# One generator per token tile for the gated-linear-attention stage of a hybrid decoder layer, with two sets of tile buffers

## The chip, the cores and the metric

The kernel runs on the 8 cores of one Trainium2 chip. Each core computes one prompt sequence of 2048 tokens and 16 sample sequences of 8 tokens, with no exchange between the cores. The metric is device time in microseconds (us) of the slowest core. TensorE (PE) multiplies matrices into PSUM banks, VectorE (DVE) and ScalarE (ACT) work element by element, GpSimd (POOL) is nearly unused here, and SyncE (SP) issues most transfers. Each engine runs its own list of instructions, with waits between the lists.

## The reference

```
h = rms_norm(x, g_pre_mix);  proj = h @ w_in          # -> q, k, v, g, gk_lr, u
lg = log_sigmoid(gk_lr @ w_gk2 + b_gk) / 16           # the gate of the GLA heads
# GLA, 4 heads, dk 64, dv 128, chunk 64, per chunk:
b = cumsum(lg);  q_dec = q*exp(b);  k_inv = k*exp(-b);  k_end = k*exp(b_last - b)
o = tril(q_dec @ k_inv.T) @ v + q_dec @ S
S = exp(b_last)*S + k_end.T @ v
o_gla = rms_norm(o) * silu(g)
# S5: 32 groups of 16 channels, each a 64-wide complex diagonal state
h_t = A*h_(t-1) + B u_t;  y = Re(C h) + D u;  y5 = rms_norm(glu(gelu(y)))
x = x + rms_norm(concat(o_gla, y5) @ w_o)
x = x + rms_norm((silu(h2 @ w_gate) * (h2 @ w_up)) @ w_down)     # h2 = rms_norm(x)
```

Outputs are the prompt and sample activations and the new GLA and S5 states of both. 16 meta tokens run ahead of the prompt.

## The kernel before, in words

The kernel has a set-up part, a mixing part over ten blocks, a barrier, and a feed-forward part. The blocks are one of 16 meta tokens, one of the 128 sample tokens, and eight prompt blocks of 256 tokens, that is of two tiles of 128 tokens each (called T0 and T1 here). Each block passes through these stages:

- Stage A (`stageA`, L667) loads the block's rows, normalises and transposes them, and projects q, k, u, the gate and the Silu branch. It runs one block ahead: while block n is in stages B and D, stage A works on block n+1. It has 15 steps for a prompt block.
- Stage C (L815) puts the S5 inputs into the tile HL.
- Stage B (`stageB`, L701) is the GLA. For each tile in turn it makes k and v (16 matmuls, L718 and L721), the gate `spt` (Exp and Ln), `kend` (L731), the decayed q and k (`qd` L745, `ki` L748), the scores `attT` (L753), and then for each of two chunks a state step: a matmul with the state copy `Sgb`, a masked `kendm` (L767), a product into PSUM, and four updates of `Sg` on DVE (L773), followed by the copy of `Sg` into `Sgb` (L776). A tail normalises the output (Square, Sqrt, a reciprocal of 512 columns at L807) and writes `mixT`. The buffers `vb`, `spt`, `qd` and so on exist once; the output sums up in bank 7.
- Stage D (`stageD`, L853) is the S5 scan, all on DVE: first 8 steps of 5 operations, then 8 groups of 5 operations, 80 in all. In the second part a small ACT copy closes each group and the next group waits for it. A cast to `Hpb` ends the stage.
- Stage E (L894) is the S5 output: 168 small matmuls that need `Hpb`, then GELU, GLU and norm. Stage F (L936) multiplies by w_o, adds the residual and stores.

The order of the work is written by Python generators. `merge` (L977) goes round and round: in each round it lets stage B run to its next `yield`, then stage D three yields, then stage A one. What is called a round below is one such turn. Stage B yields 15 times per tile, since it yields after each of the four updates of `Sg` (L775), so a prompt block's stage B has 30 rounds, stage D 27 and stage A 15. The engines then run their lists strictly as written. Waits are derived from named buffers: an instruction waits for the last writer of what it reads, and for the readers of what it overwrites.

In the sample block stage B has 16 state steps, each with its own state loaded (`S0`, L783) and stored (`S1`, L797) on the SP queue. PSUM banks 0 to 6 are given out in turn by `pbank` (L222), in the feed-forward part too.

Of the kernel before, what the change touches and what calls it, by code (L numbers as in the profile page):

```python
# [8 lines left out]
F32 = mybir.dt.float32  # L9
BF16 = mybir.dt.bfloat16  # L10
I32 = mybir.dt.int32
AF = mybir.ActivationFunctionType
ALU = mybir.AluOpType
# [169 lines left out]
def build_nc():  # L183
# [38 lines left out]
    def pbank():  # L222
        i = bank_rr[0] % 7
        bank_rr[0] += 1
        return banks[i][:, :], bank_bufs[i]
# [367 lines left out]
    vb = AR.alloc([512], BF16); b_vb = Buf("vb")  # L593
    spt = AR.alloc([256], F32); b_spt = Buf("spt")
    ebt = AR.alloc([4, 128], F32, parts=64); b_ebt = Buf("ebt")
    enbt = AR.alloc([4, 128], F32, parts=64); b_enbt = Buf("enbt")
    qd = AR.alloc([4, 128], BF16, parts=64); b_qd = Buf("qd")
    ki = AR.alloc([4, 128], BF16, parts=64); b_ki = Buf("ki")
    eet = AR.alloc([256], F32); b_eet = Buf("eet")
    kend = AR.alloc([256], BF16); b_kend = Buf("kend")  # L600
    kendm = [AR.alloc([256], BF16) for _ in range(2)]; b_kendm = [Buf("kendm0"), Buf("kendm1")]
    ebl = AR.alloc([4, 16], F32, parts=64); b_ebl = Buf("ebl")
    attT = AR.alloc([4, 128], BF16); b_attT = Buf("attT")
    osq = AR.alloc([4, 128], BF16); b_osq = Buf("osq")
# [11 lines left out]
    scP = AR.alloc([16, 16, 2], F32); scQ = AR.alloc([16, 16, 2], F32); b_sc = Buf("sc")  # L616
    h0in = yy.rearrange("p a b c -> p (a b c)")[0:16, :]; b_h0in = Buf("h0in")
# [83 lines left out]
    def stageB(b):  # L701
# [4 lines left out]
        col = 0  # L706
        for ti, (src, ntok) in enumerate(b.tiles):
            c0 = col
            col += ntok
            if kind == "sample":  # L710
                chunks = [(8 * i, 8 * i + 8) for i in range(16)]
            elif kind == "meta":
                chunks = [(0, 16)]
            else:
                chunks = [(0, 64), (64, 128)]
# [453 lines left out]
```

How the kernel before makes its waits and increments, by code:

```python
                def body(eng):  # L132
                    for (waits, fn, inc) in self.ops[ename]:
                        for (k, v) in waits:
                            eng.wait_ge(sems[k], v)
                        if fn is not None:
                            ins = fn(eng)
                            ins.then_inc(sems[inc[0]], inc[1])
```

## Time and profile before

| | |
|---|---|
| median of 2 runs | 2300.01 us (2299.16 to 2300.86) |
| profiled execution | 2298.53 us, span 2297.0 us, slowest core 7 |
| busy, share of the span | PE 1285.1 us (56%), DVE 781.3 (34%), ACT 675.7 (29%), POOL 53.4 (2%) |
| set-up and meta block | 0 to about 310 us |
| sample block | about 310 to 550 us |
| eight prompt blocks | about 550 to 1660 us, 139.9 us each, the last about 125 |
| feed-forward part | 1660 to 2297 us |

The page's slices show PE at 3 to 7 tenths in the mixing part and at 7 to 9 tenths behind it. No engine is full in the mixing part; what sets its time is a chain of waits. The rows below give the start of an instruction or a run of like instructions, how long it was, and in square brackets how long the engine had been idle before it and what released it.

### The profile page before, as it was taken

To read this page: it belongs to the slowest core of one execution; us is meant where nothing else is said; L and a number is where in the kernel's file an instruction comes from. 1 tells how busy PE (TensorE), PEld (TensorE's weight loads), DVE (VectorE), ACT (ScalarE), POOL (GpSimd) and SP (SyncE) were. 2 spreads that over 40 slices of the span, in tenths; PEclk is the share of its full clock that TensorE was granted. 3 is DMA by queue.
4 is the path that set the end of the run, shared out by engine and by line. 5 is a ranking of instruction groups with operands and counts; after the bars stand their busy time and mean duration, and the time that the engine had idled before them with its cause. 6 is when DMAs were issued, how large, how long until landed. Compare 5 with 4: busy or idle time off the path is not lost.

```text
span 2297.0 us, 26084 instructions; the slowest of 8 cores (2277.3 to 2297.0 us)
## 1 busy us (share of the span) xinstructions
PE 1285.1 (56%) x8808; PEld 783.7 (34%) x8808; DVE 781.3 (34%) x1669; ACT 675.7 (29%) x1296; POOL 53.4 (2%) x146
## 2 busy tenths in 40 slices
PE   0003555116557465663755647453349779797996
PEld 0003444114435233442433425331214334343444
DVE  0054201113534536444463544546312221313122
ACT  0210213113434234252333424332231323214122
POOL 0220000100000000000000000000000000000000
PEclk9999956555667666776666667665669989898998
DMA  0520795411001010100101001010163301203011
GB/s 17 168 74 0 88 121 89 82 33 49 1 1 56 1 56 1 38 18 0 56 1 46 10 1 56 1 37 1 57 190 114 120 28 37 74 1 110 1 39 45
DMA packets 42533, 110.03 MB, mean 48 GB/s; under 512 B 10121, under 2 KB 18674, under 8 KB 40450
## 3 DMA queue, kind: packets, MB, share of 16 engines
q1 hardware_dynamic: 38098, 90.80, 12.7%
q0 software_dynamic: 1472, 17.30, 6.2%
q8 instruction: 72, 1.18, 0.2%
q10 hardware_dynamic: 2832, 0.26, 0.1%
q14 instruction: 59, 0.48, 0.1%
HBM read 105.31 MB, written 37.63 MB: 62 GB/s over the span
## 4 chain that ended last, share of the span: by engine, by line
PE 47%; DMA 15%; ACT 14%; DVE 14%; issue 9%; DVEq 1%; SPq 1%; ACTq 0%; POOL 0%; POOLq 0%
PE bank L241 42%; DVE arena L256 8%; PE bank L239 5%; ACT arena L253 5%; ACT arena L268 4%; DMA arena<-wd_bf 3%; DVE arena L264 3%; DMA arena<-sgla 2%; DMA arena<-wu_bf 2%; ACT L253 2%; DVE arena L260 2%; DMA arena<-xp 2%; DMA arena<-w_in 1%; DMA arena<-s_c_re 1%; DMA arena<-s_c_im 1%
## 5 line engine op out<-in xcount | busy, mean ns | idle before, releaser
L241 PE MATMUL bank<-arena 128*128 128x512 bf16 (+13 forms) x7036 | 1143.4, 329 | 819.8 <-DVE arena L256 183.1
L241 PEld LDWEIGHTS bank<-arena 128*128 128x128 bf16 (+7 forms) x7036 | 689.1, 124 | 1265.9 <-issue 957.3
L256 DVE TENSOR_TENSOR arena<-arena 128x256 f32<-128x256 f32 (+7 forms) x824 | 356.2, 436 | 357.6 <-ACT arena L253 257.5
L253 ACT ACTIVATE arena<-bank 128x512 f32<-128x512 f32 (+7 forms) x355 | 171.0, 487 | 521.0 <-PE bank L241 505.4
L239 PE MATMUL bank<-arena 128*64 128x64 bf16 (+6 forms) x1772 | 145.1, 274 | 178.8 <-ACT arena L268 168.5
L239 PEld LDWEIGHTS bank<-arena 128*64 128x64 bf16 (+2 forms) x1772 | 95.0, 125 | 233.6 <-issue 221.3
L253 ACT ACTIVATE arena<-arena 128x1 f32<-128x1 f32 (+7 forms) x188 | 100.1, 533 | 251.1 <-DVE arena L264 107.5
L256 DVE TENSOR_TENSOR arena<-arena,bank 128x512 bf16<-128x512 f32 (+1 forms) x110 | 66.8, 608 | 282.8 <-PE bank L241 248.1
L264 DVE SCALAR_TENSOR_TENSOR arena<-arena,bank 64x128 f32<-64x128 f32 (+2 forms) x232 | 82.5, 356 | 209.8 <-PE bank L241 160.1
L253 ACT ACT_TABLE_LOAD x85 | 109.1, 1283 | 88.1 <-PE bank L241 58.4
L268 ACT CAST arena<-bank 64x256 bf16<-64x256 f32 (+7 forms) x166 | 70.1, 422 | 146.5 <-PE bank L241 144.5
L268 ACT CAST arena<-arena 64x512 bf16<-64x512 f32 (+3 forms) x75 | 61.6, 831 | 148.3 <-DMA arena<-sgla 93.9
L807 DVE RECIPROCAL arena<-arena 128x512 f32<-128x512 f32 x17 | 57.0, 3353 | 93.1 <-ACT arena L253 93.1
L260 DVE TENSOR_SCALAR arena<-bank,arena 128x128 bf16<-128x128 f32 (+2 forms) x108 | 38.9, 361 | 93.3 <-ACT arena L1068 59.2
L256 DVE TENSOR_TENSOR arena<-bank,arena 128x256 bf16<-128x256 f32 (+3 forms) x52 | 31.0, 597 | 110.3 <-ACT arena L253 70.9
L264 DVE SCALAR_TENSOR_TENSOR arena<-arena 64x512 bf16<-64x512 bf16 (+3 forms) x74 | 42.7, 577 | 73.1 <-ACT arena L253 67.9
L268 ACT COPY arena<-bank 128x256 f32<-128x256 f32 (+6 forms) x58 | 29.0, 501 | 106.9 <-DVE arena L269 73.3
L268 ACT COPY arena<-arena 128x32 f32<-128x32 f32 x74 | 16.0, 217 | 138.4 <-DVE arena L256 137.6
L269 DVE COPY arena<-bank 128x256 f32<-128x256 f32 (+5 forms) x51 | 24.6, 485 | 93.8 <-PE bank L241 74.8
L264 DVE SCALAR_TENSOR_TENSOR arena<-bank,arena 128x512 f32<-128x512 f32 x68 | 51.0, 751 | 7.6 <-DVE arena L1102 0.5
L260 DVE TENSOR_SCALAR arena<-arena 128x256 f32<-128x256 f32 (+6 forms) x35 | 15.8, 452 | 93.4 <-DMA arena<-w_in 90.5
L1068 ACT ACTIVATE arena<-bank,arena 128x128 bf16<-128x128 f32 x68 | 24.9, 366 | 47.0 <-DVE arena L260 47.0
(29 smaller groups left out, 212.7 us busy)
## 6 DMA issues: line engine op xcount, KB each, us to landing
arena<-x_scratch SPq DMA_DIRECT2D x34, 512.0 KB, 4.0
arena<-xp SPq DMA_DIRECT2D x32, 512.0 KB, 4.3
x_scratch<-arena SPq DMA_DIRECT2D x17, 512.0 KB, 2.9
arena<-w_in SPq DMA_DIRECT2D x8, 1032.0 KB, 8.3
yp<-arena SPq DMA_DIRECT2D x16, 512.0 KB, 2.9
wg_bf<-w_gate POOLq DMA_DIRECT2D x8, 704.0 KB, 12.9
wu_bf<-w_up POOLq DMA_DIRECT2D x8, 704.0 KB, 12.7
wd_bf<-w_down POOLq DMA_DIRECT2D x22, 256.0 KB, 4.2
```

What stands on the lines that cost most here:

```text
L239: ins = e.matmul(o, lhsT=l, rhs=r, start=st, stop=sp_, skip_group_check=True)
L241: ins = e.matmul(o, lhsT=l, rhs=r, start=st, stop=sp_)
L253: return S.op("act", lambda e: e.activation(out, in_, func, **kw), reads, writes)
L256: return S.op(eng, lambda e: e.tensor_tensor(out, a, b, op), reads, writes)
L260: return S.op(eng, lambda e: e.tensor_scalar(out, a, s1, None, op0), reads, writes)
L264: return S.op(eng, lambda e: e.scalar_tensor_tensor(out, in0, sc, in1, op0, op1), reads, writes)
L268: return S.op("act", lambda e: e.copy(out, in_), reads, writes)
L269: return S.op(eng, lambda e: e.tensor_copy(out, in_), reads, writes)
L807: S.op("dve", lambda e, o=rst[:, :, 0:ntok]: e.reciprocal(o, o), [b_rst], [b_rst])
L1068: m_=gpf_col[:, kt_:kt_ + 1]: e.mul(o, i_, m_), [bb_, b_gcol], [b_h2T])
```

## The change

The buffers of a tile are made twice (`tbs`), and each tile of a block gets a generator of its own, `stageB_tile`. `merge` takes turns between T0, T1, stage D (three yields) and stage A (one yield). A shared counter `sync["done"]` holds T1 back before its state steps until T0's state steps have been written out. The yield after each update of `Sg` becomes one yield after all four. The second output sum takes bank 6, so `pbank` deals out six banks, everywhere. To make room, the sample block's state buffers are laid over `tA`, `y5gb` and `tB`: `S0` has two halves under one name, `S0b` and `S1` exist once.

```diff
     def pbank():
-        i = bank_rr[0] % 7
+        i = bank_rr[0] % 6
...
-    vb = AR.alloc([512], BF16); b_vb = Buf("vb")
-    spt = AR.alloc([256], F32); b_spt = Buf("spt")
...
+    for k_ in range(2):
+        t_ = TB()
+        t_.vb = AR.alloc([512], BF16); t_.b_vb = Buf("vb%d" % k_)
+        t_.spt = AR.alloc([256], F32); t_.b_spt = Buf("spt%d" % k_)
...
+        t_.obank = 7 - k_
+        tbs.append(t_)
...
+    S0 = [tAf64[:, 0:512].rearrange("p (a b) -> p a b", a=4), tAf64[:, 512:1024].rearrange("p (a b) -> p a b", a=4)]
+    b_S0 = [b_tA, b_tA]
...
+    S1 = [S1x, S1x]; b_S1 = [b_y5gb, b_y5gb]
...
+    S0b = [S0bx, S0bx]; b_S0b = [b_tB, b_tB]
...
-    def stageB(b):
+    def stageB_tile(b, ti, sync):
...
+        tb = tbs[ti % 2]
...
+        while sync["done"] < ti:
+            yield
...
+                for h in range(4):
+                    stt("dve", Sg[:, h, :], Sg[:, h, :], ebl[:, h, ci:ci + 1], bks[0:64, h * 128:(h + 1) * 128],
+                        ALU.mult, ALU.add, [b_Sg, b_ebl, bbs], [b_Sg])
                 yield
...
+        sync["done"] = ti + 1
+        if need_out:
...
-        gl = [(stageB(b), 1), (stageD(b), 3)]
+        sync = {"done": 0}
+        gl = [(stageB_tile(b, ti, sync), 1) for ti in range(len(b.tiles))] + [(stageD(b), 3)]
```

On DVE, at the start of a prompt block's stages B and D, stand before: T0's `kend` (the row that reads a bank, 128x256), a memset and three scan operations of stage D, T0's `qd` (64x512), six scan operations with `ki` among them, and T0's scores (128x512 out of a bank).

```order
L256 TENSOR_TENSOR arena<-bank1,arena 128x256
L272 MEMSET arena 128x8x32
L256 TENSOR_TENSOR arena<-arena 128x256
L256 TENSOR_TENSOR arena<-arena 128x128 x2
L264 SCALAR_TENSOR_TENSOR arena<-arena 64x512
L256 TENSOR_TENSOR arena<-arena 128x256
L256 TENSOR_TENSOR arena<-arena 128x8x32
L256 TENSOR_TENSOR arena<-arena 128x256
L256 TENSOR_TENSOR arena<-arena 64x512
L256 TENSOR_TENSOR arena<-arena 128x128 x2
L256 TENSOR_TENSOR arena<-arena 128x256
L256 TENSOR_TENSOR arena<-bank5,arena 128x512
```

After the change, the same place:

```order
L256 TENSOR_TENSOR arena<-bank3,arena 128x256
L256 TENSOR_TENSOR arena<-bank1,arena 128x256
L272 MEMSET arena 128x8x32
L256 TENSOR_TENSOR arena<-arena 128x256
L256 TENSOR_TENSOR arena<-arena 128x128 x2
L264 SCALAR_TENSOR_TENSOR arena<-arena 64x512 x2
L256 TENSOR_TENSOR arena<-arena 128x256
L256 TENSOR_TENSOR arena<-arena 128x8x32
L256 TENSOR_TENSOR arena<-arena 128x256
L256 TENSOR_TENSOR arena<-arena 64x512 x2
L256 TENSOR_TENSOR arena<-arena 128x128 x2
L256 TENSOR_TENSOR arena<-arena 128x256
```

T1's `kend`, `qd` and `ki` now stand in front of the scan operations of the same round.

On DVE, at the end of the same stages, stand before: T1's last state updates (64x128) between scan operations, the last two scan operations, the reciprocal and tail of T1 (L807, bank 7, 128x4x128), and the first result of stage E (128x256 out of a bank).

```order
L264 SCALAR_TENSOR_TENSOR arena<-arena,bank3 64x128
L256 TENSOR_TENSOR arena<-arena 128x128
L256 TENSOR_TENSOR arena<-arena 128x256 x2
L264 SCALAR_TENSOR_TENSOR arena<-arena,bank3 64x128
L256 TENSOR_TENSOR arena<-arena 128x256
L256 TENSOR_TENSOR arena<-arena 128x128 x2
L264 SCALAR_TENSOR_TENSOR arena<-arena,bank3 64x128
L256 TENSOR_TENSOR arena<-arena 128x256 x2
L807 RECIPROCAL arena<-arena 128x512
L256 TENSOR_TENSOR arena<-bank7,arena 128x512
L264 SCALAR_TENSOR_TENSOR arena<-arena 128x4x128
L264 SCALAR_TENSOR_TENSOR arena<-arena,bank5 128x256
```

After the change, from T1's last tail row (128x4x128) on; all rows behind it are scan operations:

```order
L264 SCALAR_TENSOR_TENSOR arena<-arena 128x4x128
L256 TENSOR_TENSOR arena<-arena 128x256
L256 TENSOR_TENSOR arena<-arena 128x128 x2
L256 TENSOR_TENSOR arena<-arena 128x256
L256 TENSOR_TENSOR arena<-arena 128x8x32
L256 TENSOR_TENSOR arena<-arena 128x256
L256 TENSOR_TENSOR arena<-arena 128x128 x2
L256 TENSOR_TENSOR arena<-arena 128x256
L256 TENSOR_TENSOR arena<-arena 128x8x32
L256 TENSOR_TENSOR arena<-arena 128x256
L256 TENSOR_TENSOR arena<-arena 128x128 x2
L256 TENSOR_TENSOR arena<-arena 128x256 x3
```

T1's tail has moved ahead of 50 of the 80 scan operations, and nothing else stands on DVE between it and stage E.

On PE, at the start of a prompt block, stand before: T0's k, v, gate and reverse sum (the first four rows), the eight transposes of the next block's first tile (two rows 128x128 x4), T0's sums of the gate (64x2, 64x128), the transposes of the next block's second tile, and the next block's gate projection (16x256).

```order
L241 MATMUL bank6<-arena 128x256 x8
L241 MATMUL bank0<-arena 128x512 x8
L241 MATMUL bank1<-arena 128x256
L241 MATMUL bank2<-arena 128x256
L241 MATMUL bank3<-arena 128x128 x4
L241 MATMUL bank4<-arena 128x128 x4
L241 MATMUL bank5<-arena 64x2 x4
L241 MATMUL bank6<-arena 64x128 x4
L241 MATMUL bank0<-arena 128x128 x4
L241 MATMUL bank1<-arena 128x128 x4
L241 MATMUL bank2<-arena 16x256 x8
```

After the change:

```order
L241 MATMUL bank5<-arena 128x256 x8
L241 MATMUL bank0<-arena 128x512 x8
L241 MATMUL bank1<-arena 128x256
L241 MATMUL bank2<-arena 128x256
L241 MATMUL bank3<-arena 128x256 x8
L241 MATMUL bank4<-arena 128x512 x8
L241 MATMUL bank5<-arena 128x256
L241 MATMUL bank0<-arena 128x256
L241 MATMUL bank1<-arena 128x128 x4
L241 MATMUL bank2<-arena 128x128 x4
L241 MATMUL bank3<-arena 64x2 x4
L241 MATMUL bank4<-arena 64x128 x4
```

T1's k, v, gate and reverse sum (rows five to eight) now come ahead of the transposes and of T0's next rows.

## Rows read from the trace of the kernel before

**Rows 1.** Busy time by stretch: us, per engine, granted clock, DMA share, GB/s

```profile
972.00:1112.00 140.00, 80.53 (x629) 54.34 (x628) 64.53 (x138) 51.99 (x99) 0.00 (x0) 0.67 0.07 23
1532.00:1660.00 128.00, 51.17 (x352) 29.55 (x352) 64.43 (x139) 35.49 (x65) 0.00 (x0) 0.63 0.07 23
```

**Rows 2.** The same view, from first kend to last scan operation, of two prompt blocks

```profile
981.66:1053.82 72.16, 37.79 (x256) 28.27 (x256) 41.54 (x108) 29.51 (x63) 0.00 (x0) 0.64 0.03 8
1541.64:1597.41 55.77, 15.41 (x100) 9.99 (x99) 41.41 (x108) 12.81 (x28) 0.00 (x0) 0.59 0.00 1
```

**Rows 3.** Timeline of DVE, rounds 1 to 5 of a prompt block: start, us, instruction, idle before

```profile
981.66 0.43 DVE L256 TENSOR_TENSOR arena<-bank,arena 128x256 bf16<-128x256 f32 x1 [5.75 <-ACT arena L253]
989.33 0.69 DVE L264 SCALAR_TENSOR_TENSOR arena<-arena 64x512 bf16<-64x512 bf16 x1 [5.65 <-ACT arena L253]
...
998.00 1.34 DVE L256 TENSOR_TENSOR arena<-arena 128x256 f32<-128x256 f32 x3
...
1000.84 0.34 DVE L264 SCALAR_TENSOR_TENSOR arena<-arena,bank 64x128 f32<-64x128 f32 x1 [1.49 <-PE bank L241]
```

**Rows 4.** Chain of waits, the k and v matmuls of T0: start, us

```profile
971.82 4.94 PE bank L241 x16
```

**Rows 5.** Timeline of PE, same block: reverse sum, transposes with gate sums, transposes alone

```profile
979.88 1.19 PE L241 MATMUL bank<-arena 128*128 128x256 f32 x2 [2.52 <-ACT arena L253]
984.76 3.77 PE L241 MATMUL bank<-arena 128*128 128x128 bf16 x24 [3.69 <-ACT arena L633]
992.80 1.01 PE L241 MATMUL bank<-arena 128*128 128x128 bf16 x8 [4.28 <-ACT arena L633]
```

**Rows 6.** Timeline of ACT and DVE: table load, state copy to update, state copy to reciprocal

```profile
977.45 1.28 ACT L253 ACT_TABLE_LOAD   x1
...
1007.08 0.62 ACT L268 CAST arena<-arena 64x512 bf16<-64x512 f32 x1
...
1009.16 0.34 DVE L264 SCALAR_TENSOR_TENSOR arena<-arena,bank 64x128 f32<-64x128 f32 x1 [2.32 <-PE bank L241]
...
1016.73 0.60 ACT L268 CAST arena<-arena 64x512 bf16<-64x512 f32 x1
...
1020.72 3.35 DVE L807 RECIPROCAL arena<-arena 128x512 f32<-128x512 f32 x1 [5.43 <-ACT arena L253]
```

**Rows 7.** Groups by shape, one prompt block (971 to 1111 us): count, busy us, mean ns

```profile
L256 DVE TENSOR_TENSOR arena<-arena 128x256 f32<-128x256 f32 x48 | 20.2, 421 | 5.3 <-ACT arena L268 2.4
L253 ACT ACT_TABLE_LOAD x8 | 10.3, 1283 | 6.0 <-PE bank L241 3.7 <-DVE arena L256 2.2
L256 DVE TENSOR_TENSOR arena<-arena 128x128 f32<-128x128 f32 x32 | 9.2, 288 | 2.3
```

**Rows 8.** Timeline of ACT, the copies that close the last two scan groups

```profile
1050.59 0.22 ACT L268 COPY arena<-arena 128x32 f32<-128x32 f32 x1 [2.63 <-DVE arena L256]
...
1053.40 0.52 ACT L268 COPY arena<-arena 128x32 f32<-128x32 f32 x2 [2.59 <-DVE arena L256]
```

**Rows 9.** Chain of waits: the cast to Hpb, and stage E of two prompt blocks

```profile
1053.83 2.41 ACT arena L268 x2
...
1057.46 13.57 PE bank L239 x168
...
1601.85 14.35 PE bank L239 x168
```

**Rows 10.** Timeline of the sample block: state loads on SP, four state updates on DVE

```profile
398.12 0.62 SPq L278 DMA_DIRECT2D arena<-sgla  x1
...
409.49 1.23 SPq L278 DMA_DIRECT2D arena<-sgla  x1
...
479.40 0.62 SPq L278 DMA_DIRECT2D arena<-sgla  x1
...
484.89 1.67 DVE L264 SCALAR_TENSOR_TENSOR arena<-arena,bank 64x128 f32<-64x128 f32 x4 [6.32 <-PE bank L241]
...
487.39 0.62 SPq L278 DMA_DIRECT2D arena<-sgla  x1
```

More of the change, by code:

```diff
@@ new lines, in stageB_tile @@
+        tb = tbs[ti % 2]
+        vb, b_vb, spt, b_spt, ebt, b_ebt, enbt, b_enbt = tb.vb, tb.b_vb, tb.spt, tb.b_spt, tb.ebt, tb.b_ebt, tb.enbt, tb.b_enbt
+        qd, b_qd, ki, b_ki, eet, b_eet, kend, b_kend = tb.qd, tb.b_qd, tb.ki, tb.b_ki, tb.eet, tb.b_eet, tb.kend, tb.b_kend
+        kendm, b_kendm, ebl, b_ebl, attT, b_attT = tb.kendm, tb.b_kendm, tb.ebl, tb.b_ebl, tb.attT, tb.b_attT
+        osq, b_osq, rst, b_rst = tb.osq, tb.b_osq, tb.rst, tb.b_rst
+        ntok = b.tiles[ti][1]
+        c0 = sum(t[1] for t in b.tiles[:ti])
@@ new lines, in stageB_tile @@
+        if kind == "sample":
+            chunks = [(8 * i, 8 * i + 8) for i in range(16)]
+        elif kind == "meta":
+            chunks = [(0, 16)]
+        else:
+            chunks = [(0, 64), (64, 128)]
+        nci = len(chunks)
+        bkk, bbk = pbank()
+        pe([(bkk[0:ntok, 0:256], hT[:, kt, c0:c0 + ntok], win[:, kt, 256:512], kt == 0, kt == 7) for kt in range(8)],
+           [b_win, b_hT], [bbk])
+        bkv, bbv = pbank()
+        pe([(bkv[0:ntok, :], hT[:, kt, c0:c0 + ntok], win[:, kt, 512:1024], kt == 0, kt == 7) for kt in range(8)],
+           [b_win, b_hT], [bbv])
@@ new lines, in stageB_tile @@
+        act(eet[0:ntok, :], bke[0:ntok, 0:256], AF.Exp, [bbe], [b_eet])
+        tt("dve", kend[0:ntok, :], bkk[0:ntok, 0:256], eet[0:ntok, :], ALU.mult, [bbk, b_eet], [b_kend])
+        yield
+        bkb, bbb = pbank()
+        pe([(bkb[0:64, h * 16:h * 16 + nci], spt[0:ntok, 64 * h:64 * h + 64], mty["col"][0:ntok, 0:nci], True, True)
+            for h in range(4)], [mb, b_spt], [bbb])
+        act(ebl[:, :, 0:nci], bkb[0:64, 0:64].rearrange("p (h c) -> p h c", h=4)[:, :, 0:nci], AF.Exp,
+            [bbb], [b_ebl])
@@ new lines, in stageB_tile @@
+        sync["done"] = ti + 1
+        if need_out:
+            ov = bko.rearrange("p (h t) -> p h t", h=4)[:, :, 0:ntok]
+            act(osq[:, :, 0:ntok], ov, AF.Square, [bbo], [b_osq])
+            bkq, bbq = pbank()
+            pe([(bkq[:, h * 128:h * 128 + ntok], onesb, osq[:, h, 0:ntok], True, True) for h in range(4)],
+               [b_onesb, b_osq], [bbq])
+            qv = bkq.rearrange("p (h t) -> p h t", h=4)[:, :, 0:ntok]
+            act(rst[:, :, 0:ntok], qv, AF.Sqrt, [bbq, b_eps], [b_rst], bias=eps_t, scale=1.0 / 128)
+            S.op("dve", lambda e, o=rst[:, :, 0:ntok]: e.reciprocal(o, o), [b_rst], [b_rst])
+            yield
+            tt("dve", rst[:, :, 0:ntok], ov, rst[:, :, 0:ntok], ALU.mult, [bbo, b_rst], [b_rst])
+            yield
+            stt("dve", mixT[:, 0:4, c0:c0 + ntok], rst[:, :, 0:ntok], glan[:, 0:1], sg[:, :, c0:c0 + ntok],
+                ALU.mult, ALU.mult, [b_rst, b_vec, b_sg], [b_mixT])
+            yield
```

194 lines of the change are left out of this document (77 added, 117 removed).

## The prediction

> **What bounds the kernel now.** I read the busy time by stretch first. A prompt block lasts 140 us, and in it PE is busy 80.5, DVE 64.5 and ACT 52.0 us [rows 1]: no engine is full, so the block is a chain of waits. The chain of waits then says which. Stage E's 168 matmuls start at 1057.46 [rows 9], right behind the cast to `Hpb` (1053.83, 2.41 us), and that stands behind the last scan copy at 1053.40 [rows 8]. So the end of stage D, the scan on DVE, sets when stage E may start. Stages E, F and C behind it are alike in both kernels. What the change is worth is therefore read between the first `kend` at 981.66 and the last scan operation.
>
> In that stretch DVE is busy 41.54 of 72.16 us, so it stands idle 30.6 us [rows 2]. The last prompt block, which has no stage A beside it, needs 55.77 us for the same 41.41 us of work. The idle time comes from the order: in each round the scan's three operations stand behind a GLA operation that waits for ACT or PE. The clearest rows are 5.65 us before `qd` and 1.49 us before the first state update [rows 3]: the scan could have run, but stood behind them in DVE's list. The Trainium skill says the same of the engine ("TensorE: Matmul & The Clock Gate", section "Architectural detail: the array is 16× 32×32, not 1× 128×128": ACT and DVE are strict FIFO). It speaks against this change, since a wait in front of the scan holds the scan, whichever tile it belongs to; the 5.65 us agree.
>
> **What the change does, part by part.** Stage B shrinks from 30 rounds to 11, since both tiles share rounds and the state step yields once, not four times. Stage D still takes three operations a round. So only 30 of its 80 operations are dealt out before T1's tail, and 50 come behind it, alone. Before, nearly every GLA wait had scan work between it and the next; now both tiles' waits are packed into the first 11 rounds, with few scan operations to fill them, and the rest of the scan follows uncovered. I walk through the block that starts stage B at 971.82.
>
> Rounds 1 to 4. T1's k and v matmuls come behind T0's reverse sum on PE, which ends at 979.88 + 1.19 = 981.07 [rows 5]. T0's took 4.94 us [rows 4]. From their end (976.76) to the end of T0's `kend` (982.09) are 5.33 us, 1.28 of them a table load [rows 6] that T1 doesn't repeat, so 4.05. T1's `kend` ends at 981.07 + 4.94 + 4.05 = 990.1, which is 8.0 us later, and the first scan operations, the norm of the next block's first tile on ACT and its transposes on PE all stand behind it. In round 2 T1's gate sums add 3.77 - 1.01 = 2.76 us (24 matmuls with eight transposes, less eight transposes alone [rows 5]). In round 4 T1's scores add about 0.6. T1's `qd` and `ki` lie in waits. Twelve scan operations, done at 998.00 + 1.34 = 999.34 before [rows 3], are now done 11.3 us later, at 1010.7.
>
> Rounds 5 to 11, four state steps and two tails, in a row on DVE. The first step: a wait of 1.49 [rows 3] and four updates, 1.67 together [rows 10], 3.2 us. Each second step: from the state copy to the first update 1009.16 - 1007.08 = 2.08 [rows 6], 0.1 to reach the copy, and 1.67, so 3.85, twice. T0's tail with T1's first step: from the state copy to the reciprocal 1020.72 - 1016.73 = 3.99, the reciprocal 3.35 [rows 6], 0.1 and 1.67: 9.1. T1's tail has no table load: 3.99 - 1.28 + 3.35 + 0.1 = 6.2. Then two rounds of scan operations at 1.3 each (three took 1.34 [rows 3]) and the two multiplies of T1's tail, about 0.65 each: 3.9. Sum 30.1, so T1's tail ends near 1040.8. In between stand stage A's projections, one group of eight matmuls a round (a third of the 16 in 4.94 us, 1.65 at that clock); I add 1.0, between nothing and 4 x 1.65 = 6.6.
>
> The scan alone. Ten operations of its first part at 0.43 are 4.3. Each group of the second part took 1053.40 - 1050.59 = 2.81 from copy to copy, with one state update of about 0.26 in it [rows 8]: 2.55, and eight make 20.4. From the last copy to stage E were 1057.46 - 1053.40 = 4.06; T1's Square and its matmul no longer stand there, so 3.0. Stage E starts at 1040.8 + 1.0 + 24.7 + 3.0 = 1069.5 against 1057.46: **12 us later per block**. T1's tail no longer stands in stage E, but that gives nothing: stage E's last result waits for its own 13.6 us of matmuls [rows 9].
>
> The last prompt block has no norms to wait for: 1069.5 - 981.66 - 1.0 less about 9 us of waits for them (5.65 in [rows 3], a similar one before the scores) gives 78 us from `kend`, so stage E at 1541.64 + 78 = 1619.5 against 1601.85, 17 us later.
>
> The sample block changes little. Its loads already leave one by one: each stands on SP behind the store of the step before, so one buffer costs nothing (updates end at 486.56, the load leaves at 487.39 [rows 10]). A step takes 487.39 - 479.40 = 8.0 us; one took 409.49 - 398.12 = 11.4, with four steps of stage A crowded in. Now one step of stage A stands in each, which saves about 3 us. One bank fewer I cost at nothing: stage B's longest holder is k, read by `kend` before its bank comes round, and in the feed-forward part four other banks stand between a bank's filling and its reuse; if that cover failed, the waits would show in rows of PE for ACT or DVE.
>
> Sum: 7 x 12 + 17 - 3 = 98 us. The profiled execution took 2298.5 us, 1.5 below the median shown, so **2396.5 us**, 4.2% above 2300.
>
> **Bounds.** Per block, below: T1's projections at the 2.4 GHz level instead of 1.2 (half of 4.94: -2.5), a scan group as short as its operations and copy (3 x 0.421 + 2 x 0.288 [rows 7] + 0.22 = 2.06: -3.9), stage A's groups free (-1.0): +4.6. Above: scan groups at 2.81 (+2.1) and all four projection groups in the way (+5.6): +19.7. Over the kernel that is 2337 to 2457. PE now idles longer before stage E; the 14.35 us of the last block against 13.57 [rows 9] bound that at 0.8 a block, and lie inside.
>
> **Rivals.**
>
> Equal idle: the two tiles' waits overlap so well that DVE idles the same 30.6 us. Then only T1's tail is new in the stretch, 3.35 + 2 x 0.7 = 4.8 us, less 1.0 at stage E: 3.8 x 8 = 30, 2329 us. For it: T1's matmuls can run while T0 waits for ACT. Against: `kend`, `qd` and the scores of T1 all stand ahead of the scan's operations, so the scan sees the later of the two each time. 8 in 100.
>
> Faster: T1's work fills the waits that stage A's norms cause, and a full block idles no more than the last one, 55.77 - 41.41 = 14.4 us. That is 16.2 less idle and 3.8 more for the rest, 12.4 us saved in seven blocks, so about 2212. It decides from an idle time under 26.8 us. For it: those 16 us are real. Against: the norms stand behind T1's first step on ACT, so the two waits add. 7 in 100.
>
> Table loads: a block makes eight loads of 1.283 us [rows 7]. With the two tails side by side and all Silus behind them, three go away (two in the last block): 23 loads, 29.5 us. If these lay on the path and all else cancelled, the time would be 2269. Only one of the four loads of the old stage B is known to lie in front of DVE (the reciprocal's); the Silus' load is off the path. 5 in 100. The Trainium skill has this as a rule ("ScalarE: Activation LUTs", section "Table sets: the hidden batching unit": batch calls by table set, each switch is a load). The trace's 1283 ns show the loads; that fewer of them make the kernel shorter no row shows.
>
> **How the numbers follow.** The walk has 80 in 100, with its lower edge inside 2% of before. About 2% is what a measurement of this kernel can tell from no change, that is 2254 to 2346. Equal idle, table loads and that edge make 0.15 for the same, 0.07 faster, 0.78 slower. The range is 2325 to 2440: it takes in equal idle and the lower bound, and leaves out the top of the upper bound, which needs all costs at their worst together.
>
> **What would show it.** Prompt blocks 152 us apart, not 140. Two `kend` rows in a row on DVE, the second some 8 us behind the first, and the first scan operation behind it. After T1's tail about 25 us with only scan operations on DVE and PE nearly idle before stage E. Five table loads a block. The forecast is wrong if stage E starts less than 80 us after T0's `kend`, if T1's `kend` comes within 4 us, or if idle on DVE in that stretch stays under 31 us.

## The result, and the profile after

| | before | after |
|---|---|---|
| median of the runs | 2300.29 us (10 runs) | 2400.65 us (13 runs) |
| ratio, with its 95% interval | 1 | **1.0434 [1.0403, 1.0465]** |
| profiled execution, its span | 2298.53, 2297.0 us | 2395.26, 2393.4 us |
| stage E of the sample block, of the last block | 515.82, 1601.85 us | 514.47, 1698.60 us |
| first `kend` to stage E, one block | 75.80 us | 85.24 us |
| the same, last block | 60.21 us | 73.67 us |
| DVE idle, first `kend` to the cast, one block | 30.6 us | 34.9 us |

The change makes the kernel 4.3% slower. The ratio leaves out three of the runs after, in which the cores of one die ran at a lower clock; the median of the others is about 2395 us. From the sample block's stage E to the last stage E, the time grew from 1086.0 to 1184.1 us, by 98.1. That compares the slowest core of each execution; as the mean of the eight cores the same stretch grew from 1084.4 to 1176.5, by 92.1. Ahead of it no difference can be told: the sample block's stage E starts between 502.5 and 515.9 us on the eight cores before, and between 500.2 and 521.0 after.

Behind the last stage E nothing changed: 2393.4 - 1698.60 = 694.8 us against 2297.0 - 1601.85 = 695.2. So the loss lies in the eight prompt blocks, whose stages E are on average (1559.11 - 651.24) / 6 = 151.3 us apart, 139.4 before.

Where it lies inside a block shows on the timeline of DVE after (start, us, instruction, idle time before it and what ended that), which answers to [rows 3]:

```profile
1017.37 0.42 DVE L256 TENSOR_TENSOR arena<-bank,arena 128x256 bf16<-128x256 f32 x1 [5.34 <-ACT arena L253]
1023.27 0.42 DVE L256 TENSOR_TENSOR arena<-bank,arena 128x256 bf16<-128x256 f32 x1 [5.48 <-ACT arena L253]
...
1030.84 0.68 DVE L264 SCALAR_TENSOR_TENSOR arena<-arena 64x512 bf16<-64x512 bf16 x1 [5.54 <-ACT arena L253]
...
1041.29 1.29 DVE L256 TENSOR_TENSOR arena<-bank,arena 128x512 bf16<-128x512 f32 x2 [3.67 <-PE bank L241]
1042.50 1.34 DVE L256 TENSOR_TENSOR arena<-arena 128x256 f32<-128x256 f32 x3
...
1072.70 0.75 DVE L264 SCALAR_TENSOR_TENSOR arena<-arena 128x512 bf16<-128x512 f32 x1
1073.36 7.03 DVE L256 TENSOR_TENSOR arena<-arena 128x256 f32<-128x256 f32 x15
...
1083.98 2.28 DVE L256 TENSOR_TENSOR arena<-arena 128x256 f32<-128x256 f32 x5 [0.48 <-ACT arena L268]
...
1097.77 2.28 DVE L256 TENSOR_TENSOR arena<-arena 128x256 f32<-128x256 f32 x5 [0.48 <-ACT arena L268]
```

The first two rows are the `kend` of T0 and of T1. No scan operation stands between them, and DVE waits for both. The 5.54 us in front of `qd` are the 5.65 of before: they are still there, so T1's wait has come on top. The row at 1072.70 is the last of T1's tail. From 1073.36 on there are only scan operations. They last until 1100.05, 26.7 us, and PE has nothing to do meanwhile. Its row before stage E, the chain of waits there, the windows from first `kend` to the end of the scan and to stage E (columns as in [rows 1]), and the page's group of table loads:

```profile
1102.61 2.60 PE L239 MATMUL bank<-arena 128*128 128x64 bf16 x26 [28.18 <-ACT arena L268]
```

```profile
1100.44 2.03 ACT arena L268 x2
1102.61 13.74 PE bank L239 x168
```

```profile
1017.37:1100.57 83.20, 35.74 (x258) 27.37 (x255) 48.27 (x111) 29.04 (x65) 0.00 (x0) 0.68 0.02 7
1017.37:1102.61 85.24, 35.75 (x259) 27.40 (x256) 48.27 (x111) 30.93 (x65) 0.00 (x0) 0.68 0.02 7
```

```profile
L253 ACT ACT_TABLE_LOAD x62 | 79.5, 1283 | 83.0 <-PE bank L241 53.4
```

PE idles 28.18 us in front of stage E and is released by the cast to `Hpb`. DVE's 48.27 us of work include T1's reciprocal and tail (3.35 + 0.69 + 0.75 = 4.8), which before ran beside stage E; its idle time rose from 30.6 to 83.20 - 48.27 = 34.9 us. Of the 11.0 us by which the stretch to the cast grew (72.2 to 83.2), only 4.3 are therefore more idle time, and 4.8 are T1's tail, which now stands ahead of the scan's end. The table loads fell from 85 to 62, 23 fewer.

A smaller part of the loss lies between stage E and the next block's first `kend`, 65.2 us on average after and 64.2 before. One such stretch before and one after (columns as in [rows 1]):

```profile
917.18:981.66 64.48, 42.45 (x368) 25.68 (x367) 22.99 (x31) 19.61 (x33) 0.00 (x0) 0.71 0.13 42
```

```profile
952.07:1017.37 65.30, 43.54 (x372) 26.60 (x373) 18.29 (x28) 17.41 (x30) 0.00 (x0) 0.68 0.14 41
```

PE is busy 1.0 us longer there, and its granted clock is 0.68 in five of the seven stretches, where it was 0.71 or 0.72 before.

### The profile page after: what moved, and what is told of

Its sections match the earlier page's. It is cut to its first block, busy times and chain, and to the rows that moved or that the text cites. A ratio compares the mean times of both kernels' runs of the same rounds, so it can differ in the third digit from the quotient of the medians.

```text
span 2393.4 us, 26198 instructions; the slowest of 8 cores (2370.2 to 2393.4 us)
## 1 busy us (share of the span) xinstructions
PE 1295.7 (54%) x8808; PEld 786.3 (33%) x8808; DVE 801.6 (33%) x1669; ACT 648.0 (27%) x1273; POOL 52.6 (2%) x146
## 4 chain that ended last, share of the span: by engine, by line
PE 40%; DVE 19%; DMA 15%; ACT 14%; issue 10%; DVEq 1%; SPq 1%; ACTq 0%; POOL 0%; POOLq 0%
PE bank L241 35%; DVE arena L256 10%; PE bank L239 5%; ACT arena L253 5%; ACT arena L268 4%; DVE arena L264 4%; DMA arena<-xp 3%; DMA arena<-wd_bf 2%; DMA arena<-sgla 2%; DMA arena<-wu_bf 2%; ACT L253 2%; DVE arena L260 2%; DMA arena<-w_in 1%; DVE arena L269 1%; DMA arena<-s_c_re 1%
## 5 line engine op out<-in xcount | busy, mean ns | idle before, releaser
L241 PE MATMUL bank<-arena 128*128 128x512 bf16 (+13 forms) x7036 | 1157.0, 332 | 721.7 <-DVE arena L256 153.7
L268 ACT CAST arena<-arena 64x512 bf16<-64x512 f32 (+2 forms) x75 | 62.6, 835 | 143.6 <-DMA arena<-sgla 73.3
L824 DVE RECIPROCAL arena<-arena 128x512 f32<-128x512 f32 x17 | 57.0, 3353 | 42.5 <-ACT arena L253 42.5
L264 DVE SCALAR_TENSOR_TENSOR arena<-arena 128x256 bf16<-128x256 f32 (+4 forms) x74 | 42.6, 576 | 69.5 <-ACT arena L253 64.9
L269 DVE COPY arena<-bank 128x256 f32<-128x256 f32 (+5 forms) x51 | 24.5, 484 | 84.9 <-PE bank L241 62.4
```

Source lines behind the costliest of these rows:

```text
L241: ins = e.matmul(o, lhsT=l, rhs=r, start=st, stop=sp_)
L264: return S.op(eng, lambda e: e.scalar_tensor_tensor(out, in0, sc, in1, op0, op1), reads, writes)
L268: return S.op("act", lambda e: e.copy(out, in_), reads, writes)
L269: return S.op(eng, lambda e: e.tensor_copy(out, in_), reads, writes)
L824: S.op("dve", lambda e, o=rst[:, :, 0:ntok]: e.reciprocal(o, o), [b_rst], [b_rst])
```

## The experiments

Two explanations stood at the start. **Thin cover**: each round deals three scan operations, and there are fewer rounds now, so waits are not filled and the rest of the scan runs alone at the end. **Front in series** (theory B in the last expectations): T1's first steps stand ahead of the scan in the first rounds, and their waits add to T0's. A third was formed after the first four runs. **Who ends last** (theory A there): three things must be done before stage E, namely the scan, T1's tail and stage A's matmuls on PE, and a quota only chooses which of them is late. The two kernels and the twelve experiments stand in one table. Time is that of the profiled execution; "kend to E" and the idle time of DVE (length less busy time, first `kend` to the cast) are those of one full block near the middle. Blocks of one execution differ: "kend to E" is 74.1 to 75.8 in the seven full blocks before, 84.9 to 87.9 after, 74.7 to 77.7 in e1 and 69.1 to 73.6 in e10.

| run | edit | us | ratio to before, 95% | kend to E | DVE idle |
|---|---|---|---|---|---|
| before | | 2298.53 | 1 | 75.8 | 30.6 |
| after | | 2395.26 | 1.0434 [1.0403, 1.0465] | 85.2 | 34.9 |
| e1 | after, scan 7 | 2319.57 | 1.0085 [1.0049, 1.0120] | 75.7 | 25.8 |
| e2 | after, four yields | 2387.00 | 1.0376 [1.0335, 1.0417] | 86.6 | 36.4 |
| e3 | before, one yield | 2394.82 | 1.0405 [1.0375, 1.0436] | 88.1 | 38.4 |
| e4 | e3, banks and buffers | 2391.81 | 1.0391 [1.0352, 1.0430] | 88.1 | 38.3 |
| e9 | after, scan 10 | 2302.96 | 1.0014 [0.9991, 1.0037] | 76.1 | 21.9 |
| e10 | e3, scan 5 | 2273.84 | 0.9862 [0.9815, 0.9909] | 73.3 | 24.4 |
| e5 | before, A late 4 | 2268.56 | 0.9856 [0.9806, 0.9906] | 71.9 | 26.9 |
| e7 | after, scan 7, A late 4 | 2328.18 | 1.0116 [1.0050, 1.0182] | 79.6 | 21.6 |
| e11 | after, scan 10, A 2 | 2323.17 | 1.0087 [1.0037, 1.0137] | 78.8 | 32.6 |
| e12 | e3, scan 5, A late 3 | 2193.00 | **0.9552 [0.9514, 0.9589]** | 63.8 | 14.8 |
| e13 | after, scan 6, T1 late 4 | 2296.22 | 0.9997 [0.9956, 1.0039] | 74.1 | 24.2 |
| e14 | after, scan 5, A late 3, T1 late 8 | 2204.50 | 0.9605 [0.9558, 0.9652] | 63.2 | 13.7 |

### Which part of the change costs the time

**e1**, the changed kernel with more scan operations in a round:

```diff
-        gl = [(stageB_tile(b, ti, sync), 1) for ti in range(len(b.tiles))] + [(stageD(b), 3)]
+        gl = [(stageB_tile(b, ti, sync), 1) for ti in range(len(b.tiles))] + [(stageD(b), 7)]
```

> The changed kernel with one number altered: stage D gets seven yields a round instead of three, so about 77 of the 80 scan operations are dealt out before T1's tail, not 30. Theory 'thin cover' (the waits of both tiles are packed into 11 rounds with too few scan operations to fill them, and the rest of the scan runs alone): the waits before qd, the scores, the state updates and the reciprocals shrink by about 10 us a block, kend0 to the Hpb cast falls from 83 to 86 us to 71 to 76, and the time to 2290 to 2330 us. Rival 'front in series' (T1's k, v, gate and sums stand before the scan on DVE, and that alone costs the 12 us): how many scan operations a round holds doesn't matter, 2380 us or more.

Four fifths of the loss are gone (ratio 1.0085), as thin cover foretold; front in series alone would have kept it. T1's `kend` still comes 5.6 to 7.6 us behind T0's.

**e2**, the changed kernel with four rounds for each state step again:

```diff
-                yield
+                for _ in range(4):
+                    yield
```

> The changed kernel with four yields behind each chunk's four state updates instead of one, so that stage B has 23 rounds instead of 11 and only about 14 scan operations are left behind T1's tail. The updates themselves stay together. Thin cover: the waits of the state steps and reciprocals (about 6 us a block) are filled, the front's waits stay; kend0 to cast 76 to 79 us, time 2335 to 2360 us. Front in series: the time stays above 2380 us, since the front is untouched.

Thin cover missed here, and front in series was right with a time above 2380 us. The rounds are back, but the time barely moves (1.0376). Two rows of DVE say why (the reciprocal's line is L824 in the changed kernel and moves by a line here):

```profile
1043.77 5.57 DVE L256 TENSOR_TENSOR arena<-arena 128x128 f32<-128x128 f32 x12
...
1060.75 3.35 DVE L825 RECIPROCAL arena<-arena 128x512 f32<-128x512 f32 x1 [4.20 <-ACT arena L253]
```

Four rounds in a row give twelve scan operations in one lump behind the updates, where the changed kernel waits only 0.56 us, and none more in the first four rounds, where DVE waits longest. The reciprocal still waits 4.20 us. A round is worth something only where a wait is. So the number of rounds alone does not decide, and the run does not tell thin cover in the first rounds from front in series.

**e3**, the kernel before with only this part of the change, one yield behind the four updates (one generator, one set of buffers, seven banks):

```diff
-                        yield
+                    yield
```

> The kernel before with one part of the change alone: one yield behind the four state updates instead of four. One generator, one set of buffers, seven banks. Stage B has 18 rounds, so about 26 scan operations are left behind T1's tail. Thin cover: they run alone, about 12 us, and the waits of both fronts have fewer scan operations before them; 2340 to 2400 us. Front in series: tiles are not interleaved here, so 2290 to 2310 us.

This one line alone costs 4.05%; its interval overlaps that of the whole change. There is no second tile in front of the scan here, so front in series is not needed for a loss of this size. DVE in one block:

```profile
1024.08 0.68 DVE L264 SCALAR_TENSOR_TENSOR arena<-arena 64x512 bf16<-64x512 bf16 x1 [5.64 <-ACT arena L253]
...
1032.15 0.69 DVE L256 TENSOR_TENSOR arena<-bank,arena 128x512 bf16<-128x512 f32 x1 [4.26 <-PE bank L241]
...
1058.12 0.42 DVE L256 TENSOR_TENSOR arena<-bank,arena 128x256 bf16<-128x256 f32 x1 [4.04 <-ACT arena L253]
...
1063.90 0.68 DVE L264 SCALAR_TENSOR_TENSOR arena<-arena 64x512 bf16<-64x512 bf16 x1 [4.10 <-ACT arena L253]
...
1088.69 2.28 DVE L256 TENSOR_TENSOR arena<-arena 128x256 f32<-128x256 f32 x5 [0.48 <-ACT arena L268]
```

T1's `kend` and `qd` wait 4.04 and 4.10 us with three scan operations between them. In the kernel before they waited 0.73 and 1.42:

```profile
1029.66 0.43 DVE L256 TENSOR_TENSOR arena<-bank,arena 128x256 bf16<-128x256 f32 x1 [0.73 <-ACT arena L268]
...
1032.63 0.69 DVE L264 SCALAR_TENSOR_TENSOR arena<-arena 64x512 bf16<-64x512 bf16 x1 [1.42 <-ACT arena L253]
```

And 26 scan operations are left for the end (18 rounds deal 54 of 80).

**e4**, e3 with six banks and with the sample block's state buffers laid over others, as in the change:

```diff
-        i = bank_rr[0] % 7
+        i = bank_rr[0] % 6
...
+    b_S0 = [b_tA, b_tA]
...
+    S1 = [S1x, S1x]; b_S1 = [b_y5gb, b_y5gb]
...
+    S0b = [S0bx, S0bx]; b_S0b = [b_tB, b_tB]
```

> The kernel of e3_one_yield with two further parts of the change: six banks dealt out instead of seven, and the sample block's state buffers laid over tA, y5gb and tB (S0b and S1 once). Thin cover: neither costs anything, within 10 us of e3_one_yield, and the step of the sample block stays at 8 to 9.5 us. Rival 'banks and buffers': 30 us or more above e3_one_yield, with waits of PE for ACT or DVE in the feed-forward part or longer steps in the sample block.

No difference to e3. The bank and the buffers cost nothing, as the prediction had it.

### How much the order can give back

**e9**, the changed kernel with ten scan yields in a round:

```diff
+        gl = [(stageB_tile(b, ti, sync), 1) for ti in range(len(b.tiles))] + [(stageD(b), 10)]
```

> The changed kernel with ten yields of stage D a round, so that the scan is dealt out by round 8, before T1's tail (rounds 9 to 11), as in the kernel before, where the scan ended in round 27 of 30. Theory 'who ends last' (a scan that is dealt out behind stage B runs uncovered and puts T1's tail on the path): T1's reciprocal comes behind the cast again and the cast at most 66 us after kend0; stage E then waits for stage A's last projections on PE, some 5 to 9 us; 2250 to 2295 us. Rival 'front in series' (the waits of the first four rounds, T1's among them, are what was lost): they stay as they are in e1_scan7, so 2310 us or more.

It ties with before, between the two expectations. DVE's idle time falls to 21.9 us and the last scan group starts at 1041.38, but stage E starts only at 1054.97. PE, from 1042.89 on:

```profile
1042.89 12.08 PE L241 MATMUL bank<-arena 128*128 128x128 bf16 x84 [3.88 <-ACT arena L253]
1054.81 3.35 PE L239 MATMUL bank<-arena 128*128 128x64 bf16 x42
```

Of the 84 matmuls four belong to T1's tail and 80 to the last seven steps of stage A (three of 16 and four of 8). Those stand behind T1's tail in PE's list, since stage B now has 11 rounds and stage A 15. In the changed kernel they lie hidden under the scan that runs alone; here they are what ends last.

**e10**, e3 with five scan yields:

```diff
-        gl = [(stageB(b), 1), (stageD(b), 3)]
+        gl = [(stageB(b), 1), (stageD(b), 5)]
```

> e3_one_yield (one generator, one yield behind four updates, 2394 us) with five yields of stage D a round, so that the scan is dealt out by round 16 of stage B's 18. Who ends last: T1's tail comes behind the cast, no scan operations run alone, and the whole loss of e3_one_yield is gone: kend0 to cast 66 to 72 us, 2265 to 2305 us. If the single yield itself were costly (updates of Sg back to back, state copies waited for), the time would stay above 2340 us.

The line that cost 4.05% with three scan yields gives 1.4% with five. Of e3's waits, 4.59 us before `qd` and 2.41 before the scores are left in front (and 1.11 and 3.45 before T1's `kend` and `qd`):

```profile
1108.85 0.68 DVE L264 SCALAR_TENSOR_TENSOR arena<-arena 64x512 bf16<-64x512 bf16 x1 [4.59 <-ACT arena L253]
1109.46 5.05 DVE L256 TENSOR_TENSOR arena<-arena 128x256 f32<-128x256 f32 x11
1116.92 0.69 DVE L256 TENSOR_TENSOR arena<-bank,arena 128x512 bf16<-128x512 f32 x1 [2.41 <-PE bank L241]
```

**e5**, the kernel before with stage A held back by four rounds:

```diff
+    def delayed(g, n):
+        for _ in range(n):
+            yield
+        yield from g
...
-            gl.append((stageA(blocks[i + 1]), 1))
+            gl.append((delayed(stageA(blocks[i + 1]), 4), 1))
```

> The kernel before with stage A held back four rounds, so that the two norms of the next block no longer stand between T0's gate and its scores but between its state updates. If the waits of the norms (about 9 us a block in T0's front) are simply lost time, kend0 to cast falls from 72 to about 64 us, 2240 us. If they only move to the next wait on ACT (the state copy of T0's second chunk), about 4 us a block are left, 2260 to 2285 us.

The gain is that of "waits only move": the wait before `qd` falls from 5.65 to 0.95 us, and the one in front of the second state step grows from 2.32 [rows 6] to 7.43:

```profile
965.49 0.68 DVE L264 SCALAR_TENSOR_TENSOR arena<-arena 64x512 bf16<-64x512 bf16 x1 [0.95 <-ACT arena L253]
...
985.06 0.34 DVE L264 SCALAR_TENSOR_TENSOR arena<-arena,bank 64x128 f32<-64x128 f32 x1 [7.43 <-PE bank L241]
```

**e7**, e1 with stage A held back by four rounds:

```diff
+        gl = [(stageB_tile(b, ti, sync), 1) for ti in range(len(b.tiles))] + [(stageD(b), 7)]
...
+            gl.append((delayed(stageA(blocks[i + 1]), 4), 1))
```

> e1_scan7 (two tiles, seven scan operations a round) with stage A held back four rounds. Front in series: the norms no longer add to T1's front, so qd comes about 3 us and the scores about 4 us earlier; what stands in front of the state copies instead is covered by seven scan operations a round (3.2 us). kend0 to cast 64 to 68 us; but stage A then ends in round 19, behind the scan, and its last projections stand before stage E on PE, 6 to 10 us. 2260 to 2310 us, against 2321 for e1_scan7. Who ends last: no gain, 2315 us or more, since the last to end is stage A.

As who ends last expected. DVE idles only 21.6 us, but the chain of waits goes through stage A's matmuls, which now have 19 rounds beside stage B's 11:

```profile
1055.39 7.94 PE bank L241 x48
1063.34 12.95 PE bank L239 x168
```

### Putting the pieces together

**e11**, e9 with two yields of stage A in a round, so that its matmuls don't end last:

```diff
-            gl.append((stageA(blocks[i + 1]), 1))
+            gl.append((stageA(blocks[i + 1]), 2))
```

> Edit: the changed kernel with ten yields of stage D and two of stage A in a round, so that the scan is dealt out by round 8 and stage A by round 8, and T1's state steps and tail stand last. With ten yields and stage A at one, stage E started at 1054.97, although the last scan operation ended at 1043.6: PE worked from 1042.89 to 1054.8 through 84 matmuls, of which 80 are stage A's last projections, queued behind T1's Square matmul. If what ends last in the written order sets the time (theory A), these projections now run earlier, in PE's idle time, and stage E follows the cast by about 4 us: some 7 us less in each of seven blocks, 2240 to 2275 us, and fewer than 10 matmuls stand on PE between the Square of T1 and stage E. If T1's front in series is what costs (theory B), the projections only push T1's front and the state steps back by as much, and the time stays at 2290 to 2320.

The forecast of theory A failed, that of B was nearly met (2323.17 us against at most 2320). The matmuls are gone from in front of stage E (four are left), but the norms of stage A now come in the first rounds and hold up `qd` for longer than in e9, where it waited 1.74 us:

```profile
1003.89 0.68 DVE L264 SCALAR_TENSOR_TENSOR arena<-arena 64x512 bf16<-64x512 bf16 x1 [6.90 <-ACT arena L253]
```

**e12**, e10 with stage A held back by three rounds:

```diff
+        gl = [(stageB(b), 1), (stageD(b), 5)]
...
+            gl.append((delayed(stageA(blocks[i + 1]), 3), 1))
```

> Edit: the kernel before with one yield behind the four updates, five yields of stage D, and stage A held back by three rounds. Alone, the first two took 27 us off and stage A four rounds late took 32 us off. If both gains come from the same idle time on DVE (the waits of T0's qd and scores for ACT), they do not add: 2255 to 2280. If they are two different stretches they add: 2235 to 2255. If stage A, now 18 rounds of 18, ends last, its last projections stand in front of stage E on PE and the time is 2280 to 2310.

All three expectations were too slow: 0.9552, with a block 12.0 us shorter (75.8 to 63.8). The two gains of 1.4% (e10 and e5) give 4.5% together. Behind `kend`, the timeline of DVE has no wait until the second state step:

```profile
925.31 0.42 DVE L256 TENSOR_TENSOR arena<-bank,arena 128x256 bf16<-128x256 f32 x1 [5.33 <-ACT arena L253]
...
928.30 0.68 DVE L264 SCALAR_TENSOR_TENSOR arena<-arena 64x512 bf16<-64x512 bf16 x1
928.90 5.05 DVE L256 TENSOR_TENSOR arena<-arena 128x256 f32<-128x256 f32 x11
933.87 0.69 DVE L256 TENSOR_TENSOR arena<-bank,arena 128x512 bf16<-128x512 f32 x1
...
941.67 1.67 DVE L264 SCALAR_TENSOR_TENSOR arena<-arena,bank 64x128 f32<-64x128 f32 x4 [1.16 <-PE bank L241]
```

ACT shows the reason. Before, between the exponential for `kend` (981.17) and the two for `qd` (988.62), the norm of the next block's tile (L633) and its two copies run:

```profile
981.17 0.38 ACT L253 ACTIVATE arena<-bank 128x256 f32<-128x256 f32 x1 [1.54 <-PE bank L241]
...
983.37 1.15 ACT L633 ACTIVATE arena<-arena 128x1024 bf16<-128x1024 f32 x1
985.44 1.26 ACT L268 CAST arena<-bank 128x512 bf16<-128x512 f32 x2 [0.93 <-PE bank L241]
...
988.62 1.07 ACT L253 ACTIVATE arena<-bank 64x512 f32<-64x512 f32 x2 [1.64 <-PE bank L241]
```

In e12 the exponentials come 2.76 us after the first, not 7.45, and the norm follows:

```profile
924.82 0.39 ACT L253 ACTIVATE arena<-bank 128x256 f32<-128x256 f32 x1 [1.53 <-PE bank L241]
...
927.58 1.07 ACT L253 ACTIVATE arena<-bank 64x512 f32<-64x512 f32 x2 [1.64 <-PE bank L241]
...
930.46 1.15 ACT L633 ACTIVATE arena<-arena 128x1024 bf16<-128x1024 f32 x1
```

What stage A costs a block is the stretch from `kend` to the cast in a full block, less that in the last block, which has none: 72.2 - 56.6 = 15.6 us before, 71.3 - 59.1 = 12.2 in e10, 68.3 - 57.2 = 11.1 in e5, and 61.8 - 59.1 = 2.7 in e12. Where the norms are late and the scan has five operations in each round, stage A is all but free; either alone leaves most of its price. That is why the two do not add but do more. From the sample block's stage E to the last one, as a mean of the eight cores, e10 saves 23.9 us, e5 19.2 and e12 88.6. The pieces are not separated exactly: e5 holds stage A back by four rounds and e12 by three, and no run holds it back with one yield and a quota of three.

Another 14.5 us of the gain (mean of the eight cores) lie ahead of the sample block's stage E, and ACT shows the same order there. Before, it waits 35.33 us for the load of the next block's rows in front of the norm, and the exponentials for `qd` stand behind that:

```profile
351.33 1.06 ACT L253 ACTIVATE arena<-arena 128x1024 bf16<-128x1024 f32 x1 [35.33 <-DMA arena<-xp]
...
358.52 1.07 ACT L253 ACTIVATE arena<-bank 64x512 f32<-64x512 f32 x2 [1.57 <-PE bank L241]
```

In e12 they come first:

```profile
337.46 1.07 ACT L253 ACTIVATE arena<-bank 64x512 f32<-64x512 f32 x2 [1.57 <-PE bank L241]
...
360.43 1.06 ACT L253 ACTIVATE arena<-arena 128x1024 bf16<-128x1024 f32 x1 [4.88 <-DMA arena<-xp]
```

**e13**, the changed kernel with T1's generator held back by four rounds, and six scan yields:

```diff
+        gl = [(delayed(stageB_tile(b, ti, sync), 4 * ti), 1) for ti in range(len(b.tiles))] + [(stageD(b), 6)]
```

> Edit: the changed kernel with T1's generator held back by four rounds, so that T1's front stands beside T0's state steps and not beside T0's front, and six yields of stage D in a round, which deals the scan out in 14 rounds; both sets of buffers are used. If T1's front in series with T0's in the first rounds is what is left of the loss once the scan is covered (theory B), the kend of T1 comes 15 us or more behind that of T0, the first wait of 6 us for it goes under scan operations, and the time falls below the kernel before: 2240 to 2280. If only what ends last counts (theory A), the time is that of the order with ten scan yields, since stage A and T1's tail still end last: 2290 to 2315.

T1's `kend` came 24.6 to 26.2 us behind T0's in the full blocks, and the time stayed at that of before (0.9997): taking T1's front out of T0's first rounds gave nothing by itself. `qd` of T0 still waits 4.15 us there, for the exponentials behind stage A's norm, and the scan ends last again:

```profile
984.47 0.68 DVE L264 SCALAR_TENSOR_TENSOR arena<-arena 64x512 bf16<-64x512 bf16 x1 [4.15 <-ACT arena L253]
```

**e14**, the changed kernel in nearly the order of e12:

```diff
+        gl = [(delayed(stageB_tile(b, ti, sync), 8 * ti), 1) for ti in range(len(b.tiles))] + [(stageD(b), 5)]
...
+            gl.append((delayed(stageA(blocks[i + 1]), 3), 1))
```

> Edit: the changed kernel, with its two sets of buffers and six banks, in nearly the order of the one-generator kernel that took 2198 us: T1's generator held back by eight rounds, so that its front comes beside T0's tail, five yields of stage D in a round, stage A held back by three. If the loss was only the order in which the work is dealt out (theory A), the buffers and banks cost nothing here too and the time is 2180 to 2220, with 15 to 17 us of idle time on DVE between the first kend and the last scan operation. If the second set of buffers, the lost bank or the closer tails have a price of their own that the late scan of the other kernels hid, it is 2230 to 2270. Under 2175 would say that the one round in which the two tiles overlap is worth something by itself.

0.9605, as theory A had it, with 13.7 us idle, a little under the 15 to 17 expected. Its interval overlaps e12's at the edge, and e14 is 0.5% slower: from the sample block's stage E to the last one its eight cores take 1000.0 to 1004.7 us, those of e12 993.7 to 999.1. So the second set of buffers, the six banks and the overlap of one round give nothing, and together cost at most about half a per cent. The loss of the changed kernel comes from the order in which it deals out its work. Window of e12 and of e14, from first `kend` to the cast:

```profile
925.31:987.08 61.77, 40.26 (x256) 29.33 (x255) 46.97 (x111) 31.09 (x66) 0.00 (x0) 0.67 0.03 9
```

```profile
936.17:997.28 61.11, 35.35 (x256) 26.15 (x255) 47.37 (x111) 29.79 (x64) 0.00 (x0) 0.72 0.03 10
```

## Why the prediction was right, point by point

**Sum and sign.** It said 98 us; the ratio makes it 0.0434 x 2300.29 = 99.8, and the two profiled executions differ by 96.7. The likeliest case was the walk, and the walk is what the trace shows: two `kend` rows in a row, then nothing but scan operations behind T1's tail, PE idle before stage E. Its terms, in the block that starts at 1017.37:

| term | predicted | measured |
|---|---|---|
| T1's `kend` behind T0's end | 8.0 us | 5.90 here, up to 7.55 in other blocks |
| twelve scan operations done later than before | 11.3 | 26.47 - 17.68 = 8.8 |
| rounds 5 to 11, to the end of T1's tail | 30.1 + 1.0 | 1073.45 - 1043.84 = 29.6 |
| the scan alone, 50 operations | 24.7 | 1100.05 - 1073.36 = 26.7 |
| last scan operation to stage E | 3.0 | 1102.61 - 1100.05 = 2.6 |
| T0's `kend` to stage E | 87.8 | 85.24 here, 86.4 as the mean of seven blocks |
| stage E later, per full block | 12 | 11.9 (mean of seven; 10.0 to 13.5), of which 11.1 from `kend` on |
| stage E later, last block | 17 | 15.1, of which 13.5 from `kend` on |
| stage E to the next `kend` | 0 | 1.0 (65.2 against 64.2) |
| sample block | -3 | -1.4 on the slowest cores, +1.1 as the mean of eight: not to be told |
| one bank fewer | 0 | 0 (694.8 against 695.2 us behind the last stage E; e4) |

That the sum came out so close is in part luck. From `kend` to stage E it had 7 x 12 + 17 = 101 us, and the trace has 91.3: the first rounds and the rounds behind them were priced too high (by 2.5 and 1.5 us in this block), the scan alone too low (by 2.0). Another 6.8 us lie between stage E and the next `kend`, where the prediction had nothing, since it took the stages E, F and C to be alike in both kernels. And the time is set by the slowest core, which differs by 98.1 us over the blocks, where the mean of the eight cores differs by 92.1.

Two of the terms can be traced. T1's k and v were priced at the 4.94 us of T0's [rows 4]; in this block T0's last matmuls and T1's sixteen, 20 in all, took 5.29 us, in another 6.87:

```profile
1015.59 5.29 PE L241 MATMUL bank<-arena 128*128 128x256 f32 x20 [2.92 <-ACT arena L253]
```

```profile
1316.19 6.87 PE L241 MATMUL bank<-arena 128*128 128x256 f32 x20 [3.07 <-ACT arena L253]
```

The granted clock is 0.74 from 1015.59 to 1021.00 and 0.55 from 1316.00 to 1323.00, where 0.5 is the level of 1.2 GHz and 1 that of 2.4: the first stretch was in part at the higher level, the second nearly all at the lower. The lower bound in the prediction was the higher level. The scan alone went the other way. The prediction took its price from [rows 8], where a group has a state update in its middle, and took the update off in full, which gave 2.55 us a group; alone, five operations take 2.28 and the next group waits 0.48 for the ACT copy, 2.76. Before, the update had stood in that wait (0.23 us of it were left at 1050.98), so that leaving it out saves less than its length.

**The rivals.** Equal idle did not come: DVE idles 34.9 us in the stretch, not 30.6. Table loads: 23 went away, as counted, and the time is longer. The Trainium skill's rule in "ScalarE: Activation LUTs", section "Table sets: the hidden batching unit", to batch activations by set, is obeyed here to the extent of 29.5 us less on ACT. It did not set the sign, and no run shows what these loads are worth by themselves. (e14 has 78 loads, e12 has 85, and e14 is not the faster one.) The rival on the other side, T1's work in the waits of the norms with the idle time of a full block at the 14.4 us of the last one, did not happen in this kernel. But its price was sound. It said 2212 us for an idle time of 14.4, and e12 and e14 have 14.8 and 13.7 with 2193.0 and 2204.5. The seven blocks of 12.4 us that it reckoned are 87 us, and the prompt blocks of e12 are 88.6 us shorter than before. They reach it by moving the norms and raising the quota, not by interleaving.

**What the prediction did not separate.** It told the loss as one walk: T1's front in the first rounds (11.3 us) and too few scan operations in the rounds behind it. The runs show that the second is enough. With one generator and the single yield (e3) no T1 stands in the first rounds, and the loss is the same. With the front interleaved and the scan dealt out (e9), the time is that of before. The walk's first term is really there on the timeline, but T1's front has to wait somewhere: in e3 it waits later, with as little cover. So the cause is the order: too few scan operations stand between one wait and the next, and what is left of the scan runs alone at the end. A higher quota takes the loss back in both kernels (e1 and e9, e10). Merging the four yields behind the updates into one, which the prediction named in half a sentence, is enough for a loss of this size by itself. That it is the only part of the change which is enough is not shown: e2 gives the rounds back in places without a wait and still loses 3.8%, and no run interleaves the two tiles with the yields left between the updates.

**The strict order on DVE and ACT**, for which the prediction named the Trainium skill ("TensorE: Matmul & The Clock Gate", section "Architectural detail: the array is 16× 32×32, not 1× 128×128"), is seen in each of these kernels: the 5.65 us in front of `qd` go to 0.95 in e5 and to nothing in e12 by a change of order alone, which on ACT puts the exponentials ahead of the norm.

## What to carry to other kernels

When work is dealt out in turns, a yield is a price: whoever merges two yields into one, or runs two generators side by side, must count the rounds again and raise the quota of the work that fills the waits, or it will run alone at the end. Rounds added where nothing waits do not help (e2). Look at what each engine has in front of its longest wait, on the engine that it waits for too: moving two norms on ACT behind two exponentials, with enough scan work beside them, was worth 4.5%, where either alone was worth 1.4%. Judge a second set of buffers only with the order put right, since otherwise it is the order that is measured.

## What the runs showed of the hardware

Stage E's matmuls took 13.74 us after PE had been idle for 28.18 us, against 13.57 before [rows 9]. As the mean of the seven full blocks it is 13.85 against 13.62: the long idle time cost at most about 0.2 us there, although 0.8 had been allowed for it.

The same 20 matmuls took 5.29 us in one block and 6.87 in another of the same execution, with about 3 us of idle time in front of them in both, at granted clocks of 0.74 and 0.55. What decides between the two was not found.

Dependent work that passes from DVE to ACT and back costs 0.48 us of DVE each time in the uncovered scan, for a copy of 0.22 us; the seven of them in the block shown are 3.4 us, which are gone where stage B's operations stand between the groups (e12's last groups).
